# Output projection by blocks of 256 columns with the router behind each block, and experts chosen by counting

## What was changed

The projection runs as eight products of 256 columns, in turn for the two tiles of each block of columns. Behind the first half of each block's products come the two transposes of the block before, and behind the block come its router products; adds, squares and copies go by the same blocks. The weights of the projection are loaded by blocks of columns, and their buffers come free one by one. The norm's gain is multiplied into the router weights once per layer, with one more small load. The row scale uses a form with one step less. The group and the experts are found by counting, for each candidate, how many others beat it, in place of maxima and marks. The transposes of the scores (`sT`) move behind the gate products of each round. The keep-awake products ahead of the ranks go from 18 to 10.

```diff
-AWAKE_FIRST, AWAKE_ROUTE, AWAKE_LAST = 8, 18, 16
+WO_BLOCKS = 4
+WB = D // WO_BLOCKS
+AWAKE_FIRST, AWAKE_ROUTE, AWAKE_LAST = 8, 10, 16
...
-        for t in range(TT):
-            for j in range(2 * t, 3 if t == 0 else 4):
-                if (t, j) != (1, 2):
-                    p.add(("wo", l, j), "dve")
-            for j in range(2 * t, 2 * t + 2):
-                p.add(("tr2", l, j), "dve" if j % 2 == 0 else "act")
-        p.add(("route", l), "dve")
-        p.add(("rank", l), "dve")
+        for n in range(2 * WO_BLOCKS):
+            if n:
+                p.place(("tr2", l, n - 1), "dve", 3 + (n - 1) % 2)
+            p.place(("wo", l, n), "dve", n % 3)
+        p.place(("route", l, 0), "dve", 5)
+        p.place(("tr2", l, 2 * WO_BLOCKS - 1), "dve", 3 + (2 * WO_BLOCKS - 1) % 2)
+        p.place(("route", l, 1), "dve", 6)
+        p.place(("rank", l), "dve", 7)
...
             p.add(("gather", l, q, 1), "act", 4)
+            p.add(("eg", l, q), "act", 4)
             p.add(("sT", l, q), "act", 4)
-            p.add(("eg", l, q), "act", 4)
...
-        return ("wo", l, 3)
+        return ("wo", l, 2 * i + 1)
...
-    return (("s", l, 5), ("kT", l, 3), ("pvm", l, 1), ("wo", l, 0), ("wo", l, 3), ("route", l))[k]
+    return (("s", l, 5), ("kT", l, 3), ("pvm", l, 1), ("wo", l, 0), ("wo", l, 2 * WO_BLOCKS - 1), ("route", l, 1))[k]
...
-                    sp.dma_start(wr[l][:, :, 0:NG], A["w_router_group"][l].rearrange("(p c) n -> p c n", c=DC)).then_inc(s, 16)
-                    sp.dma_start(wr[l][:, :, NG:], A["w_router_expert"][l].rearrange("(p c) n -> p c n", c=DC)).then_inc(s, 16)
+                    with nc.allow_non_contiguous_dma("router weights by blocks of 128 rows"):
+                        sp.dma_start(gain_cp[l][:], A["ffn_norm"][l].rearrange("(c p) -> p c", p=P)).then_inc(s, 16)
+                        sp.dma_start(wr[l][:, :, 0:NG], A["w_router_group"][l].rearrange("(c p) n -> p c n", p=P)).then_inc(s, 16)
+                        sp.dma_start(wr[l][:, :, NG:], A["w_router_expert"][l].rearrange("(c p) n -> p c n", p=P)).then_inc(s, 16)
...
+                elif name == "wo":
+                    dst, src = block_unit(name, l, i), w_o[l, :, WB * i:WB * (i + 1)].rearrange("(c p) n -> p c n", p=P)
+                elif name == "wy":
+                    src, k = w_y[i // 2][l], i % 2
...
+            def turn_block(l, n):
+
+                k, t = n // TT, n % TT
+                wait_read(pe, "wo", l, n)
+                ps = begin("tr2", l, n)
+                for i in range(2):
+                    c = 2 * k + i
+                    mm = pe.transpose(ps[:, i * P:(i + 1) * P], xs[:, t, c * P:(c + 1) * P], ident[:])
+                mm.then_inc(pe_done, 1)
+
+            def route_block(l, n):
+
+                k, t = n // TT, n % TT
+                ps = begin("route", l, t) if k == 0 else B("route", l, t)
+                wait_read(pe, "tr2", l, n)
+                for c in range(2 * k, 2 * k + 2):
+                    mm = pe.matmul(ps[:, 0:NG + E], hT[:, c, t * P:(t + 1) * P], wr[l][:, c, :],
                                    start=c == 0, stop=c == DC - 1)
-                return mm
+                if k == WO_BLOCKS - 1:
+                    mm.then_inc(pe_done, 1)
...
-                for k in range(4):
-                    wait_unit(pe, "wo", l, k)
-                for j in range(4):
-                    ps = begin("wo", l, j)
-                    t, hh = j // 2, j % 2
+                for n in range(2 * WO_BLOCKS):
+                    k, t = n // TT, n % TT
+                    if t == 0:
+                        wait_unit(pe, "wo", l, k)
+                    ps = begin("wo", l, n)
                     for c in range(DC):
-                        if j == 0 and c == DC - 2:
+                        if n == 0 and c == DC - 2:
                             wait_merged(pe, l, 1, 3)
-                        if j == 3 and c == HC:
-                            logits = begin("route", l)
-                            route_tile(logits, l, 0)
-                        w = rows_unit("wo", l, c // 2)
-                        mm = pe.matmul(ps[:, :], merged[:, c, t * P:(t + 1) * P], w[:, c % 2, hh * 512:(hh + 1) * 512],
+                        if n and c == HC:
+                            turn_block(l, n - 1)
+                        mm = pe.matmul(ps[:, 0:WB], merged[:, c, t * P:(t + 1) * P], block_unit("wo", l, k)[:, c, :],
                                        start=c == 0, stop=c == DC - 1)
                     mm.then_inc(pe_done, 1)
-                    if j == 2:
-                        wait_read(pe, "wo", l, 1)
-                        turn_x("tr2", l, 0)
-                wait_read(pe, "wo", l, 3)
-                turn_x("tr2", l, 1)
-                route_tile(logits, l, 1).then_inc(pe_done, 1)
+                    if n == 0:
+                        pe.wait_ge(wr_ready, l + 1)
+                    else:
+                        route_block(l, n - 1)
+                turn_block(l, 2 * WO_BLOCKS - 1)
+                route_block(l, 2 * WO_BLOCKS - 1)
...
+                    wait_read(pe, "gather", l, pr, 0)
+
+
+                    for e in range(QE):
+                        wait_unit(pe, "eg", l, QE * pr + e)
+                    expert_products("eg", l, pr, range(DC)).then_inc(pe_done, 1)
                     pe.wait_ge(pw_ready, 2 * (QUADS * l + pr) + 2)
                     ps = begin("sT", l, pr)
                     for t in range(TT):
                         mm = pe.transpose(ps[:, t * P:(t + 1) * P], PW[pr % 2][:, t, :, :], ident[:])
                     mm.then_inc(pe_done, 1)
-                    wait_read(pe, "gather", l, pr, 0)
-
-
-                    for e in range(QE):
-                        wait_unit(pe, "eg", l, QE * pr + e)
-                    expert_products("eg", l, pr, range(DC)).then_inc(pe_done, 1)
...
+            def block_squares(l, n):
+
+                k, t = n // TT, n % TT
+                col = (t, 4 + t, 6 + t, 2 + t)
+                total, mean = (nst[:, i, col[k]:col[k] + 1] for i in range(2))
+                so_far = nst[:, 1, col[k - 1]:col[k - 1] + 1] if k else epst[:, 0:1]
+                wait_read(act, "wo", l, n)
+                link(act.activation(yS[:, 0:WB], xs[:, t, k * WB:(k + 1) * WB], ACT.Square, accum_out=total))
+                if k < WO_BLOCKS - 1:
+                    link(act.activation(mean, total, ACT.Identity, scale=1.0 / D, bias=so_far))
+                else:
+                    link(act.activation(mean, total, ACT.Ln, scale=1.0 / D, bias=so_far))
+                    act.activation(nst[:, 2, t:t + 1], mean, ACT.Exp, scale=-0.5, bias=log_k[:, 0:1]).then_inc(ss_ready, 1)
...
-            def estimate(n, t):
+            def row_scale(n, t, before):
                 dve.wait_ge(ss_ready, TT * n + t + 1)
-                r, mean, correction = nst[:, 2, t:t + 1], nst[:, 2, 2 + t:3 + t], nst[:, 2, 4 + t:5 + t]
-                link(dve.tensor_scalar(mean, nst[:, 0, 2 + t:3 + t], 1.0 / D, nst[:, 1, t:t + 1], ALU.mult, ALU.add))
-                link(dve.scalar_tensor_tensor(out=correction, in0=mean, scalar=r, in1=r, op0=ALU.mult, op1=ALU.mult))
-                link(dve.tensor_scalar(correction, correction, -0.5, 1.5, ALU.mult, ALU.add))
-                return r, correction
-
-            def row_scale(n, t):
-
-                r, correction = estimate(n, t)
+                r, mean, error = nst[:, 2, t:t + 1], nst[:, 2, 2 + t:3 + t], nst[:, 2, 4 + t:5 + t]
                 rn = nst[:, 3, 6 + t:7 + t]
-                ins = dve.tensor_tensor(rn, r, correction, ALU.mult)
-                ins.then_inc(rn_ready, 1)
+                link(dve.tensor_scalar(mean, nst[:, 0, 2 + t:3 + t], -1.0 / D, nst[:, 1, before + t:before + t + 1], ALU.mult, ALU.subtract))
+                link(dve.scalar_tensor_tensor(out=error, in0=mean, scalar=r, in1=r, op0=ALU.mult, op1=ALU.mult))
+                dve.tensor_scalar(rn, error, ROOT_C, r, ALU.add, ALU.mult).then_inc(rn_ready, 1)
                 dve.wait_ge(rn_ready, TT * n + t + 1)
                 return rn
+
+            def logits(l, t):
...
+            def logits(l, t):
+                wait_pe(dve, "route", l, t)
+                done(dve.scalar_tensor_tensor(out=lg[:, t, :], in0=B("route", l, t)[:, 0:NG + E], scalar=nst[:, 3, 6 + t:7 + t],
+                                              in1=rbias[l][:, :], op0=ALU.mult, op1=ALU.add), "route", l, t)
...
+                dve.tensor_tensor(wr[l][:, :, :], wr[l][:, :, :], gain_cp[l][:, :].unsqueeze(2).to_broadcast([P, DC, NG + E]),
+                                  ALU.mult).then_inc(wr_ready, 1)
...
-                add_tile("wo", l, 0)
-                add_tile("wo", l, 1, [0])
-                turned("tr2", l, 1, hT, 0)
-                rn = [row_scale(2 * l + 1, 0)]
-                add_tile("wo", l, 1, [1])
-                turned("tr2", l, 1, hT, 1)
-                rn.append(row_scale(2 * l + 1, 1))
-
```

(127 more changed lines are left out.)

17 lines of the change are left out of this document (7 added, 10 removed).

## The program it belongs to

```python
def hybrid_layer(x, ...):
    ...
    x = x + merged @ w_o                      # (256, 1024) @ (1024, 1024)
    h2 = rms_norm(x, ffn_norm)
    x = x + hierarchical_moe(h2, ...)

def hierarchical_moe(h, w_rg, b_rg, w_re, b_re, w_g, w_u, w_d):
    g_prob = softmax(hf @ w_rg + b_rg)        # 4 groups
    g_w, g_idx = top_k(g_prob, 1)
    e_logits = (hf @ w_re + b_re).reshape(B * S, 4, 8)
    e_sel = einsum("nge,ng->ne", e_logits, one_hot(g_idx[:, 0], 4))
    e_w, e_idx = top_k(softmax(e_sel), 2)     # 2 of the group's 8 experts
    e_w = e_w / sum(e_w)
    combine = sum(one_hot(g_idx * 8 + e_idx, 32) * (g_w * e_w)[..., None], axis=1)
    for e in range(32):
        act = silu(hf @ w_g[e]) * (hf @ w_u[e])     # 1024 -> 256
        out = out + combine[:, e:e + 1] * (act @ w_d[e])
    return out
```

## The kernel as it stood

| | |
|---|---|
| median of three runs | 1050.02 us |
| the profiled execution | 1045.74 us, its span 1044.0 us |
| matmul engine (PE) busy | 953.1 us, 91% |
| weight loads (PEld) busy | 672.3 us, 64% |
| VectorE (DVE) busy | 365.4 us, 35% |
| ScalarE (ACT) busy | 181.4 us, 17% |
| mean granted clock | 0.967 |
| chain that ended last | PE 75%, DMA 16%, DVE 4%, issue 2%, ACT 1% |
| read from HBM | 283.77 MB, 69.5% of the DMA engines' span |

### Its profile

The page is one execution under the profiler, slowest core; times in us unless marked ns, Lnnn a source line. Parts: engine busy times, 40 slices in busy tenths (PEclk is TensorE's granted clock), DMA queues, the critical chain, the costliest instruction groups (busy, mean ns, idle before and its releaser), DMA issues.

```text
span 1044.0 us, 14357 instructions
## 1 busy us (share of the span) xinstructions
PE 953.1 (91%) x6196; PEld 672.3 (64%) x6196; DVE 365.4 (35%) x671; ACT 181.4 (17%) x428; POOL 14.4 (1%) x44
## 2 busy tenths in 40 slices
PE   8999999999988988897899999999999988877765
PEld 5788787888564544553548887888884744444433
DVE  2123633873244130321130416548643342211103
ACT  3140103110031110111120401121101311110102
POOL 0000000000000000000000000000000000000000
PEclk9999999999998997998999999999999989998989
DMA  9974226442559999999999142444533699999993
GB/s 269 352 267 161 81 88 235 161 180 105 199 238 373 422 424 423 424 422 424 410 269 390 57 160 81 158 165 161 202 139 143 245 422 422 422 424 422 424 422 162
DMA packets 78496, 285.78 MB, mean 274 GB/s; under 512 B 20320, under 2 KB 22368, under 8 KB 53472
## 3 DMA queue, kind: packets, MB, share of 16 engines
q1 hardware_dynamic: 78432, 284.84, 69.5%
HBM read 283.77 MB, written 1.05 MB: 273 GB/s over the span
## 4 chain that ended last, share of the span: by engine, by line
PE 75%; DMA 16%; DVE 4%; issue 2%; ACT 1%; SPq 1%; DVEq 0%; ACTq 0%
PE bank L662 29%; PE bank L722 8%; DMA area<-in_w_exp_down 8%; PE bank L949 5%; DMA ring<-in_w_exp_down 5%; PE bank L734 5%; PE bank L676 5%; PE bank L1012 4%; PE bank L1024 4%; PE bank L982 3%; DMA hT<-in_w_exp_up 3%; DVE area L1642 2%; PE bank L901 1%; PE bank L868 1%; PE bank L694 1%
## 5 line engine op out<-in xcount | busy, mean ns | idle before, releaser
L662 PE MATMUL bank<-hT,ring 128*128 128x256 f32 x1408 | 308.9, 379 | 0.0
L662 PEld LDWEIGHTS bank<-hT,ring 128*128 128x128 f32 x1408 | 266.9, 190 | 37.9 <-issue 1.9
L734 PE MATMUL bank<-ring,area 128*32 128x256 f32 x1408 | 122.5, 389 | 9.1 <-DMA hT<-in_w_exp_up 4.6
L734 PE MATMUL bank<-area 128*32 128x256 f32 x544 | 100.1, 393 | 7.6 <-DMA ring<-in_w_exp_up 5.4
L734 PEld LDWEIGHTS bank<-ring,area 128*32 128x32 f32 x1408 | 61.1, 112 | 42.6 <-issue 14.1
L722 PE MATMUL bank<-area,ring 128*128 128x256 f32 x384 | 86.5, 379 | 0.0
L1012 PE MATMUL bank<-ring,area 128*32 128x512 f32 x368 | 65.2, 662 | 19.1 <-DMA area<-in_w_exp_down 8.8
L1024 PE MATMUL bank<-area 128*128 128x512 f32 x128 | 64.3, 649 | 19.9 <-issue 19.9
L1299 DVE RECIPROCAL area<-area 128x512 f32<-128x512 f32 x24 | 80.5, 3353 | 0.8
L722 PEld LDWEIGHTS bank<-area,ring 128*128 128x128 f32 x384 | 73.0, 190 | 9.9
L982 PEld LDWEIGHTS bank<-area 128*128 128x128 f32 x512 | 61.1, 196 | 9.0 <-issue 9.0
(11 more groups left out here) (263 smaller groups left out, 827.3 us busy)
## 6 DMA issues: line engine op xcount, KB each, us to landing
ring<-in_w_in SPq DMA_DIRECT2D x48, 1024.0 KB, 9.9
ring<-in_w_exp_down SPq DMA_DIRECT2D x47, 1024.0 KB, 19.0
ring<-in_w_exp_gate SPq DMA_DIRECT2D x45, 1024.0 KB, 21.8
ring<-in_w_exp_up SPq DMA_DIRECT2D x45, 1024.0 KB, 20.5
area<-in_w_exp_gate SPq DMA_DIRECT2D x18, 1024.0 KB, 18.2
area<-in_w_exp_up SPq DMA_DIRECT2D x16, 1024.0 KB, 25.0
area<-in_w_exp_down SPq DMA_DIRECT2D x16, 1024.0 KB, 24.5
ring<-in_w_o SPq DMA_DIRECT2D x8, 1024.0 KB, 6.8
```

The costliest lines, as they stand in the source:

```text
L662: mm = pe.matmul(ps[:, b * T:(b + 1) * T], w[c // HC][:, c % HC, c0:c0 + P], hT[:, c, :], start=c == 0, stop=c == DC - 1)
L734: mm = pe.matmul(ps[mine, 0:FE], xe[:, c, mine], in_unit(name, l, QE * pr + e)[:, c, :], start=c == 0, stop=c == DC - 1, skip_group_check= ...
```

## Measured

The edit hardly moved the run time (+0.27%).

The changed kernel takes 1051.54 us, median of 11 runs (1050.04 to 1053.39), where the kernel before takes 1048.27 us on the same chip (11 runs, 1046.73 to 1050.24). The ratio is 1.0027, with an interval from 1.0016 to 1.0038.

The account below looks back on a forecast made before the run. Matmul engine and expert choice bound the kernel up to the first gather, the weight stream behind it. Projection even, choice 1.7 and about 2.2 us, transposes and row scales some 0.4: together 4.2 us, so 1045.9 us, range 1041.8 to 1049.2.

Parts of the forecast that it names:

- its terms, 1.7, 2.2 and 0.4: Savings in us: choice in layer 0, choice in layer 1 (about), and moved score transposes with shorter row scales (some).
- The step on the projection: Output projection, layer 0: last product ends at about 299.3 instead of 297.0, tail 2.5 us instead of 4.8; comes out even.
- a new wait of 0.8 us: Start of layer 0's projection: last merge add ends at 270.1, first block asks for it after 2.6 us instead of 5.2.
- the cut from 18 to 10 keep-awake products: Ahead of the ranks, layer 1: 36 keep-awake products that took 5.4 us become 20; part of about 2.2 us saved.
- The step that the weight stream, once restarted, hands every microsecond on one for one: Behind the first gate products: bringing them forward moves the stream and the end one for one; DMA share is 1.01.
- a stream that takes the gain back as a rival: Weight stream takes back the gain and the time stays at 1050; no chance of its own, within 0.2% had 0.18.
- The choice: Logits to membership on VectorE: 20 small steps become ten, 4.3 us become 2.6; saves 1.7 in layer 0, about 2.2 in layer 1.
- the 0.4 us summed for this and the row scales: Score transposes moved behind the gate products and shorter row scales give some 0.4 us in all.
- The projection by blocks was forecast to come out even: Output projection to logits: moved work and new wait delay the last product, the shorter tail gives it back.
- 5.2 us over eight blocks, 0.65 each: Within the projection: 16 transposes and 16 router chunks take 1.8 and 3.4 us, seven of eight blocks between products.
- The rival that was named, 0.4 us of waiting for VectorE in each group: Interleaved transposes and router products break the run of products: 3 us per layer, time 1052; slower had chance 0.07.

Follow-up runs that it names:

- the choice alone: Kernel before with only the choice by counting, 10 keep-awake products and no list of block offsets: 1049.25 us, ratio 0.9999 (0.9985 to 1.0012).
- the kernel before with its ring moved: Kernel before with the ring and hT moved from 128 bytes past a multiple of 256 onto one: 1046.82 us, ratio 0.9980.
- the projection alone: Changed kernel with the old choice by maxima and marks and 18 keep-awake products, area at byte 157184: 1052.19 us, ratio 1.0024.

## Review

### Why the prediction was wrong

The forecast was 4.2 us faster (its terms, 1.7, 2.2 and 0.4, add up to 4.3); the change came out 3.3 us slower (1051.54 against 1048.27 us). Ratios are to the kernel before; the changed kernel's is 1.0027. The main cause is that three costs, none of them in the work that the change speeds up, took back more than the choice by counting gave. With all three taken out (other banks, 14 keep-awake products instead of 10, the large area back in its place) the changed kernel is 0.46% faster than the kernel before (ratio 0.9954, interval 0.9938 to 0.9970; 1044.40 against 1049.79 us), about the 0.4% that was forecast.

- **The step on the projection failed: it left out a wait for a PSUM bank, by the ratios the largest cost.** That step said that the moved transposes and router products and a new wait of 0.8 us, for the last merge add only, cost as much as the shorter tail gives back, with the last product ending at 299.3 us. It ended at 301.9. The engine waited 2.66 us in layer 0, because the first block writes the bank out of which VectorE still reads the last merge product; only then could even its first product start. With the blocks in other banks the wait is 0.70 us, the stream restarts 1.85 us earlier, and the ratio goes from 1.0027 to 0.9988, which is 2.5 to 5.7 us. The new order of banks in the plan was in the diff, and the step checked the data and not the bank. The wait can't simply be left out: the Trainium skill, PSUM — Partial Sum Buffer, section PSUM bank collisions raise a hardware error, says that accesses have to be guarded by bank and quadrant, by bank in the simple version, and not by address. No run here left the wait out. In layer 1 the first block had another bank than the last merge product, and there the wait was 0.7 us.
- **The clock in the first gather was left out of the sum.** The prediction took the cut from 18 to 10 keep-awake products ahead of the product that ranks the tokens as pure gain. In layer 0 they ended at 306.4; the engine was then idle but for five small products until 308.73, and the gather ran at a granted clock of 0.69, that is partly at 1.2 instead of 2.4 GHz, and took 5.44 instead of 3.81 us. With 14 products it took 3.81 us, the stream restarted 1.61 us earlier, and the ratio went from 1.0027 to 1.0004. That 14 products gain time is shown; that they do it by their number is not. With blocks and 10 products the gather was slow in layer 0 of all three profiles, but at full clock in layer 1 of the same three, behind the same products and the same 2.35 us. With the choice alone and 10 products it was fast in both layers. With 14 all four gathers were fast, with 18 two of eight were slow (5.44 us): one in the kernel before with its ring moved, one in the projection alone.
- **The step that the weight stream, once restarted, hands every microsecond on one for one took the stream's own speed as given.** The new table of 64 elements in place of 8, with the other small tensors, moved the large area from byte 157184 to 157408 of each partition. Five of the twenty weight buffers lie in it, and the saturated stretches then move 420 instead of 423 GB/s at the same DMA share. With the area moved back the changed kernel goes to 423 and its ratio to 1.0011, a step no larger than its uncertainty; with 224 bytes of padding alone the kernel before falls to 420 and is 0.16% slower (1.0016, interval 1.0002 to 1.0029). The four kernels profiled with the area at the first byte moved 423 GB/s, the five with it at the second 420 or 421. The prediction had named a stream that takes the gain back as a rival, without a cause for it.
- **The choice was sized well on its path.** From the first step to the membership it takes 2.7 us where 2.6 was forecast and 4.3 was measured before. In layer 1 the way from the projection to the gather is 1.8 us shorter with everything, 2.4 with the choice alone; 2.2 was forecast. As a kernel of its own the choice gave nothing (ratio 0.9999), but against the kernel before with the same shifted area (1.0016) it gave 0.17%, 1.8 us, with an uncertainty of 0.19%; in its profile layer 0 lost the gain to a clock that fell at the router products (granted 0.65, then 0.50 in the keep-awake products). Moving the score transposes behind the gate products took 0.2 us off the way from the gather to the restart in layer 1 (7.46 against 7.67), in line with the 0.4 us summed for this and the row scales in both layers.
- **The projection by blocks was forecast to come out even, and apart from the bank it nearly does.** The transposes and router products put between the products cost 0.67 us a block (adds of two blocks are 4.12 us apart, the products alone take 3.45), where 5.2 us over eight blocks, 0.65 each, were summed, and the tail from the last product to the logits took 2.8 us where 2.5 was forecast and 4.8 stood before. The rival that was named, 0.4 us of waiting for VectorE in each group, did not come: the trace shows no wait between the blocks. The changed kernel ended slower, as that rival had it, but by other ways.

The restart of the stream sums it up. It was forecast 1.7 us earlier in layer 0, and came 2.67 later, 0.3 of which the kernel brought from its start (first products 9.73 against 9.43 us); in layer 1, measured from the start of the projection, it came 1.99 us earlier. From the restart in layer 0 to the first product behind its experts it took 1.9 us longer than before (210.29 against 208.39), and with the area back 0.3 (208.64). This goes with the rate in all ten profiles: 207.5 us at 426 GB/s, 208.4 to 209.2 in the four at 423, 209.7 to 211.3 in the five at 420.

What stays open: behind the restart in layer 1 the changed kernel took 3.0 us longer than before (213.37 against 210.35), and with the area back, at 423 GB/s, still 213.9. The traces show where: the last up products got their weights 2.5 and 1.8 us later behind the restart. In these two the stream moved only 311 and 331 GB/s in the first 10 us, against 354 to 360 in the eight other profiles; why is not known. And these up products ran at a granted clock near 0.5 and took 3.43 and 3.64 us instead of 1.93, so that the last down products no longer waited for their weights but for the engine. This last loss was in none of the three profiles of the kernel before and its padded forms, and in all seven of kernels with the choice or the blocks; with all three costs out it still held the last down products up by 0.6 us, while the up products got their weights as soon behind the restart as before. What brings the clock down there was not tried.

### What to carry to other kernels

When a diff hands out PSUM banks anew, look up for each first writer who reads that bank last and when: a data dependency that is met can still wait for a bank. When a kernel is bound by its weight stream, a new small tensor ahead of the buffers is a change to the stream; read the GB/s at a DMA share of 1 before and after, and keep the buffers on multiples of 256 bytes, where they moved most here. Shortening a wait in front of matmuls and thinning the keep-awake products are two changes: look at the first products behind for the clock that they got.

### What the runs showed of the hardware

- **The byte at which a buffer begins sets what a saturated stream moves.** In 160 us it was 67.2 MB with the area's five buffers 224 bytes past a multiple of 256, 67.7 MB with them on one, and 68.2 MB with the other fifteen brought onto one as well (from 128 past); each step is 0.7%. Padding and the order of declarations made these steps; the transfers, their sizes and their sources were the same. The Trainium skill, DMA: Bandwidth & Descriptors, section How a descriptor splits into AXI transactions, says that a transfer off a 256-byte boundary starts at the boundary below it and pays for the bytes in between; it tells this of bytes that are fetched. An estimate by that page: 224 bytes on 8 KB are 2.7%, on a quarter of the transfers 0.7%, which the first step agrees with; 128 bytes on three quarters would be 1.2%, which the second step does not reach. That buffers 224 and 128 bytes past such a multiple cost is thus shown here, for the buffers that are written to; the page's size only for one of the two, and that the boundary is 256 bytes and not another was not tried.
- **The granted clock of the same short stretch differs from execution to execution.** In the kernel before the 36 keep-awake records of layer 0 took 4.26 us in one profile, at a granted clock of 1.00, and 5.78 in another, at 0.72, with no edit but padding:

```profile
301.16 4.26 PE L648 MATMUL bank<-ident 128*128 128x128 f32 x36
```

```profile
301.62 5.78 PE L648 MATMUL bank<-ident 128*128 128x128 f32 x36
```

  The same 24 records of the first block took 5.42 us at 1.00 behind the 2.66 us of waiting in the changed kernel, and 7.11 us at 0.76 behind as long a wait in the kernel with the projection alone. Differences of 1 to 2 us in such a stretch can't be read from one trace of each kernel.
